# Gate products of a hybrid layer: high and low part of the frames as one moving operand of 512 columns

## The chip, the cores and the metric

The kernel runs as one program on the 8 cores of one Trainium2 chip. Each core takes 264 of the 2112 rows (64 decode rows, then 2048 prompt rows) and recomputes by itself what it needs of the rows before its own, so no core waits for another. The metric is the device time of the slowest core in microseconds, a median over runs; beside it stands one profiled execution with its trace.

## The reference, cut to what matters

One layer is computed: HGRN2 gated linear recurrence, then a SwiGLU channel mixer, both on RMS-normed inputs with a residual.

```python
h = _rmsnorm(x, norm_mix[layer])
q, f, i, g = jnp.split(h @ w_in, [nk, 2 * nk, 2 * nk + HG_HEADS * HG_DV], axis=-1)
fg = lb + (1.0 - lb) * jax.nn.sigmoid(f)          # forget gates, 8 heads of 128
k = 1.0 - fg
logf = jnp.log(fg)
# state <- diag(fg) state + k^T i, row by row (in chunks); o = q state
o = _rmsnorm(o, out_gain) * silu(g) @ w_out
x = x + o
gate, up = jnp.split(_rmsnorm(x, norm_ffn) @ w_gu, 2, axis=-1)
x = x + (silu(gate) * up) @ w_down
```

The other mixers' states are passed through unchanged.

## The kernel before

Every product is made in three parts, since one fp32r operand holds only the high part of an fp32 value: high x high, high weights x low frames, low weights x high frames, all summed in one PSUM bank (the helper `three`).

**First stage, the gate products.** The rows ahead of a core's own are taken in 7 blocks b of 256 rows (NB), in reversed order of time. For each block and each of 8 feature tiles m there is a product J = 8b + m (`forget`, 56 in all): 8 contraction tiles k, three matmuls of 256 columns each, into the first 256 columns of a bank. Five banks take turns (F_BANK), so product J waits only for the bank of J - 5 to be read (`fn_ready`). Then, per product:

- VectorE (`normed`) multiplies the bank by the row factors of the block, `rstd_pre`, into `fn[:, J % 2]`; ScalarE takes its sigmoid; VectorE (`decay`) rescales it to the forget gate and scans it with a running product into `cum[:, J % 2]`, starting from `carry`.
- GpSimd (`decayed_keys`) takes differences of neighbours of `cum` into `k_dec` and copies its last column to `carry`, which raises `carry_ready`.
- TensorE turns the keys of product J - 5 after product J (`turn_keys`, two transposes), and ScalarE copies them from PSUM to `kraw`, scaled (`keep_keys_turned`).

VectorE's program for J is: `normed(J)`, in some products two slices of the next block's `x_low`, then `decay(J - 1)`; behind J = 45 to 48 it combines keys and in the last block it splits keys and frames. ScalarE's program for J is: `sigmoid(J)`, two slices of `x_high`, a square of frames, or the column factors (`column_ln`, `column_exp`, `lay_factors`), which need another activation table, then `keep_keys_turned`, then in one product of a block `keep_factors`. `spread_factors` is a matmul that lays a block's factors over the partitions after the products in SPREAD_AFTER.

The next block's frames are split as they come: ScalarE writes the high part (`x_pre_hi`), VectorE the rest (`x_pre_lo`), double-buffered by block. The forget weights are loaded and split piece by piece ahead of the first 8 products, after WARM matmuls on ones.

**After it.** Key sums (`key_sums`, 49 steps of 12 matmuls of 512 columns: 7 products of a fast matrix multiplication of frames and keys) make the state ahead of the own rows; then own forget gates, queries, values and state, scores and outputs, the output projection, gate and up products of the channel mixer (`gate_up_products`), and the down products. Each engine's order is written out by hand, with semaphores.

Of the kernel before, what the change touches and what calls it, by code (L numbers as in the profile page):

```python
# [75 lines left out]
GU_FIRST = 2  # L76
WARM = 20

# [17 lines left out]

SPREAD_AFTER = (3, 10, 14) + tuple(KT * b + 5 for b in range(2, BLOCKS - 1))
OWN_X_AT, PIECES_AT, OWN_NORM_AFTER = 41, 43, 46
# [58 lines left out]
def hybrid_layer(nc, x_pre, x_own, x_tok, w_all, small, state_in, y_t, state_mid, state_end,  # L157
# [72 lines left out]

    x_pre_hi = then("x_pre_hi", [P, 2, KT, TB], F32R, start=region_m, end=region_m_end)
    x_pre_lo = then("x_pre_lo", [P, 2, KT, TB], F32R)
    kt_hi = [then("kt_hi_even", [P, HALF_T, HALF], F32R, start=region_w, end=region_x), None]
# [76 lines left out]
    xsq_ready, ssq_ready, norm_done = sem("xsq_ready"), sem("ssq_ready"), sem("norm_done")  # L310
    ln_done, rstd_ready = sem("ln_done"), sem("rstd_ready")
    f_done, fn_ready, sig_ready, f_ready, scan_ready = sem("f_done"), sem("fn_ready"), sem("sig_ready"), sem("f_ready"), sem("scan_ready")
    k_dec_ready, carry_ready = sem("k_dec_ready"), sem("carry_ready")
# [100 lines left out]
    with nc.Block() as block:  # L414

        @block.tensor
        def _(pe):
# [21 lines left out]
            def forget(b, m):  # L439

                J = KT * b + m
                if J >= len(F_BANK):
                    pe.wait_ge(fn_ready, J - len(F_BANK) + 1)
                for k in range(KT):
                    if b == 0 and k == 0:

                        pe.wait_ge(wf_lo_ready, m + 1)
                    if m == 0:

                        pe.wait_ge(x_lo_ready, KT * b + k + 1)  # L450
                    mm = three(bank[F_BANK[J % len(F_BANK)]][:, 0:NB], wf_hi[:, m, tile(k)], wf_lo[:, m, tile(k)],
                               x_pre_hi[:, b % 2, k, 0:NB], x_pre_lo[:, b % 2, k, 0:NB], k == 0, k == KT - 1)
                mm.then_inc(f_done, 1)
# [321 lines left out]
            for k in range(KT):  # L775

                pe.wait_ge(h2_lo_ready, k + 1)
                for n in range(GU_FIRST):
                    if k == 0:
                        gate_up_starts(n)  # L780
                    gate_up_products(n, k)
            for n in range(GU_FIRST, 2 * FT):
                gate_up_starts(n)
# [25 lines left out]
        def _(act):  # L809
# [23 lines left out]
            def x_high(b, k):  # L833
# [3 lines left out]
                elif k == 0:  # L837
                    act.wait_ge(x_loaded, 16 * b)
                    if b > 1:

                        act.wait_ge(f_done, KT * (b - 1))
                act_fn(x_pre_hi[:, b % 2, k, 0:NB], x_raw[:, k * NB:(k + 1) * NB], ACT.Copy, scale=gmix[:, k:k + 1]).then_inc(x_hi_ready, 1)

# [39 lines left out]
            def own_norm():  # L883
# [3 lines left out]
                act.wait_ge(ln_done, 1)  # L887
                act_fn(rstd[:], rstd[:], ACT.Exp, scale=-0.5).then_inc(rstd_ready, 1)

            def sigmoid(J):  # L890
# [74 lines left out]
            for k in range(KT):  # L965
                x_high(0, k)
            forget_weights_high(1)
            square_frames(0, 0)
            forget_weights_high(2)
            square_frames(0, 1)  # L970
# [5 lines left out]
            forget_weights_high(4)  # L976
            act_fn(table_load[:, 2:3], eps[:], ACT.Sigmoid)
            keep_factors(0)
            forget_weights_high(5)
            for J in range(KT * BLOCKS):  # L980
# [18 lines left out]
                if b == BLOCKS - 1 and m >= KT - AHEAD:  # L999
                    frames_high(m - (KT - AHEAD))  # L1000
                if step == "row":
                    keep_factors(b + 1)
# [32 lines left out]
            for m in range(KT - 1):  # L1035
                after_piece(m)
                if m == KT - 2:
                    for d in range(KT // 2):
                        scale_sums(2, d)

# [93 lines left out]
            y_high(7)  # L1134
            for h in range(2, HEADS - 1):
                after_piece(3 * KT + h)


            for m in range(KT):

                act.wait_ge(x1_ready, m + 1)
                act_fn(h2_hi[:, m], x1[:, m], ACT.Copy, scale=gffn[:, m:m + 1]).then_inc(h2_hi_ready, 1)
                square(1, m, x1[:, m])
            after_piece(4 * KT - 1)
            after_piece(4 * KT)
# [34 lines left out]
        def _(dve):  # L1180
# [17 lines left out]
            def x_low(b, k):  # L1198

                dve.wait_ge(x_hi_ready, KT * b + k + 1)  # L1200
                if b < BLOCKS:
                    hi, lo, src = x_pre_hi[:, b % 2, k, 0:NB], x_pre_lo[:, b % 2, k, 0:NB], x_raw[:, k * NB:(k + 1) * NB]
                else:
# [4 lines left out]
            def normed(b, m):  # L1208
# [6 lines left out]
                if J >= 2:  # L1215
                    dve.wait_ge(scan_ready, J - 1)
                nc.vector.tensor_tensor(fn[:, J % 2], bank[F_BANK[J % len(F_BANK)]][:, 0:NB], rstd_pre[:, b % 2], ALU.mult).then_inc(fn_ready, 1)

# [174 lines left out]
            for m in range(KT):  # L1393
                own_normed(m)
                split_lo(RING + m)
                if m >= 1:
                    own_gates(m - 1)
            own_gates(KT - 1)

# [11 lines left out]
            for m in range(KT):  # L1411
                query(m)
                after_piece(m)
                if 1 <= m <= 4:
                    gate_sums(2 * m - 2)
                    gate_sums(2 * m - 1)
                if m in (5, 6):
                    for d in (2 * (m - 5), 2 * (m - 5) + 1):
                        add_first_product(2, d)
            dve.wait_ge(gcum_ready, HEADS)  # L1420
# [177 lines left out]
            for m in range(KT):  # L1598
                dve.wait_ge(out_done, m + 1) if m < KT - 1 else dve.wait_ge(pieces_done, done(P_OUT + KT - 1))
                nc.vector.tensor_tensor(x1[:, m], bank[m][:, 0:TB], x1[:, m], ALU.add).then_inc(x1_ready, 1)  # L1600
                if m >= 1:
                    h2_low(m - 1)
            h2_low(KT - 1)
            after_piece(4 * KT - 2)
            after_piece(4 * KT - 1)
# [117 lines left out]
        def _(sp):  # L1723
# [47 lines left out]
            for i in range(1, KT):  # L1771
                stage_piece(i)
                if i <= TILES:
                    load_frames_whole(0, i - 1)
            for b in range(1, BLOCKS):
# [114 lines left out]
```

## Time and profile before

| what | us |
|---|---|
| median of 3 runs | 687.46 (687.44 to 687.97) |
| profiled execution, its own time | 689.58 |
| its span, on the slowest core | 687.9 |
| spans of the 8 cores | 683.8 to 687.9 |
| TensorE busy | 674.7 |
| VectorE, ScalarE, GpSimd busy | 458.8, 395.4, 114.7 |

The profiled execution is one run with a recorder; its span is from the first to the last instruction of the slowest core. Busy time of TensorE counts the time in which at least one matmul is in flight: matmuls overlap, so the pace of a stream is read from the starts of its matmuls and not from their durations.

### The profile page before, as it was taken

The numbers are of one execution on the slowest core, as the hardware profiler recorded it, in microseconds if no ns is written. First come the engines' busy times: TensorE is split into PE (matmuls) and PEld (weight loads), VectorE is DVE, ScalarE is ACT, GpSimd is POOL, SyncE is SP. The second block draws the span as 40 slices with busy tenths as digits, with TensorE's granted clock in tenths as the row PEclk, the third lists the DMA queues.
The fourth block names the chain that finished last, engine by engine and source line by source line (L and its number), as shares of the span: only waits on it lengthen the run. The fifth ranks groups of instructions, "written<-read, shape, count | busy, mean of one in ns | idle before, by whom it ended". The sixth has DMA issues, their size and how long they took to land.

```text
span 687.9 us, 12792 instructions; the slowest of 8 cores (683.8 to 687.9 us)
## 1 busy us (share of the span) xinstructions
PE 674.7 (98%) x5074; PEld 645.4 (94%) x5074; DVE 458.8 (67%) x728; ACT 395.4 (57%) x695; POOL 114.7 (17%) x233
## 2 busy tenths in 40 slices
PE   7899999999999999999999999999999999999998
PEld 7899999999988888888999999999999999999998
DVE  4486866667579786779669687529756666665442
ACT  6679776866376555348585632467665444444331
POOL 1044432234330000004000000000303222221000
PEclk9999999999999999999999999999999999999999
DMA  8723433070028333575444325316567655555671
GB/s 235 247 108 87 124 123 122 3 215 2 2 72 218 108 107 97 145 237 194 127 153 123 96 89 183 127 60 198 172 185 228 181 182 182 182 174 173 185 199 34
DMA packets 31307, 97.68 MB, mean 142 GB/s; under 512 B 3744, under 2 KB 4768, under 8 KB 30176
## 3 DMA queue, kind: packets, MB, share of 16 engines
q1 hardware_dynamic: 30672, 94.76, 45.2%
q0 software_dynamic: 576, 2.10, 1.2%
q8 instruction: 40, 0.66, 0.4%
q14 instruction: 19, 0.16, 0.1%
HBM read 94.46 MB, written 3.18 MB: 142 GB/s over the span
## 4 chain that ended last, share of the span: by engine, by line
PE 82%; DVE 8%; ACT 4%; DMA 2%; issue 2%; POOL 1%; SPq 1%; DVEq 0%; ACTq 0%
PE bank L419 24%; PE bank L420 24%; PE bank L421 24%; PE bank L579 4%; DMA w_stage<-w_all 2%; DVE w_lo L1190 2%; PE bank L461 2%; PE bank L679 1%; PE bank L719 1%; PE bank L564 1%; ACT w_hi L826 1%; DVE cum L1227 1%; PE bank L702 1%; DVE gcum L1409 1%; DVE h_lo L1594 1%
## 5 line engine op out<-in xcount | busy, mean ns | idle before, releaser
L826 ACT ACTIVATE w_hi<-w_raw 128x1024 fp32r<-128x1024 f32 (+1 forms) x108 | 112.1, 1042 | 136.6 <-PE bank L421 101.3
L1190 DVE TENSOR_TENSOR w_lo<-w_raw,w_hi 128x1024 fp32r<-128x1024 f32 (+1 forms) x108 | 130.0, 1207 | 79.1 <-ACT w_hi L826 78.9
L419 PE MATMUL bank<-x_pre_hi,wf_hi 128*128 128x256 f32 x448 | 132.0, 295 | 5.7 <-DVE wf_lo L1184 3.5
L420 PE MATMUL bank<-x_pre_lo,wf_hi 128*128 128x256 f32 x448 | 126.4, 282 | 0.0
L421 PE MATMUL bank<-x_pre_hi,wf_lo 128*128 128x256 f32 x448 | 126.4, 282 | 0.0
L419 PE MATMUL bank<-h_hi,w_hi 128*128 128x264 f32 x352 | 100.7, 286 | 0.7 <-DVE w_lo L1190 0.7
L420 PE MATMUL bank<-h_lo,w_hi 128*128 128x264 f32 x352 | 99.7, 283 | 0.0
L421 PE MATMUL bank<-h_hi,w_lo 128*128 128x264 f32 x352 | 99.7, 283 | 0.0
L419 PEld LDWEIGHTS bank<-x_pre_hi,wf_hi 128*128 128x128 f32 x448 | 85.2, 190 | 6.5 <-DVE wf_lo L1184 3.9
L420 PEld LDWEIGHTS bank<-x_pre_lo,wf_hi 128*128 128x128 f32 x448 | 85.4, 191 | 0.0
L421 PEld LDWEIGHTS bank<-x_pre_hi,wf_lo 128*128 128x128 f32 x448 | 85.1, 190 | 0.0
L419 PEld LDWEIGHTS bank<-h_hi,w_hi 128*128 128x128 f32 x352 | 66.3, 188 | 1.4 <-DVE w_lo L1190 0.9
L420 PEld LDWEIGHTS bank<-h_lo,w_hi 128*128 128x128 f32 x352 | 66.3, 188 | 0.0
L421 PEld LDWEIGHTS bank<-h_hi,w_lo 128*128 128x128 f32 x352 | 66.0, 187 | 0.0
L419 PE MATMUL bank<-x_hi,w_hi 128*128 128x264 f32 x192 | 55.1, 287 | 0.0
L420 PE MATMUL bank<-x_lo,w_hi 128*128 128x264 f32 x192 | 54.4, 283 | 0.0
L421 PE MATMUL bank<-x_hi,w_lo 128*128 128x264 f32 x192 | 54.4, 283 | 0.0
L905 ACT ACTIVATE kraw<-bank,rstd_col 128x128 f32<-128x128 f32 x112 | 34.6, 359 | 34.3 <-PE bank L461 34.3
L419 PE MATMUL bank<-a_hi,w_hi 128*128 128x264 f32 x176 | 50.1, 285 | 0.0
L421 PE MATMUL bank<-a_hi,w_lo 128*128 128x264 f32 x176 | 50.0, 284 | 0.0
L420 PE MATMUL bank<-a_lo,w_hi 128*128 128x264 f32 x176 | 49.7, 282 | 0.0
L1716 POOL TENSOR_TENSOR gate_n<-gate_n,rstd 128x264 f32<-128x264 f32 x22 | 31.3, 1423 | 97.5 <-ACT gate_n L1157 97.5
(216 smaller groups left out, 1617.8 us busy)
## 6 DMA issues: line engine op xcount, KB each, us to landing
w_raw<-w_all SPq DMA_DIRECT2D x100, 512.0 KB, 3.7
xk_raw<-x_tok SPq DMA_DIRECT2D x63, 256.0 KB, 3.9
xt<-x_tok SPq DMA_DIRECT2D x14, 512.0 KB, 8.9
x_raw<-x_pre SPq DMA_DIRECT2D x6, 1024.0 KB, 7.0
w_stage<-w_all SPq DMA_DIRECT2D x8, 512.0 KB, 9.3
w_raw<-w_all SPq DMA_DIRECT2D x8, 384.0 KB, 3.1
x_own_raw<-x_own SPq DMA_DIRECT2D x1, 1056.0 KB, 8.2
x<-x_own SPq DMA_DIRECT2D x1, 1056.0 KB, 9.7
```

The lines of the kernel that those rows point to most:

```text
L419: pe.matmul(out, sta_hi, mov_hi, start=start, stop=False, skip_group_check=loose)
L420: pe.matmul(out, sta_hi, mov_lo, start=False, stop=False, skip_group_check=loose)
L421: return pe.matmul(out, sta_lo, mov_hi, start=False, stop=stop, skip_group_check=loose)
L461: mm = pe.transpose(bank[T_BANK[J % 2]][:, tile(i)], k_dec[:, J % 4, tile(i)], ident[:])
L564: mm = pe.matmul(bank[J % OWN_BANKS][:, S_AT:S_AT + P], m_sum[:, dt, tile(m)], w_raw[:, (P_I + m) % RING, tile(dt)], start=False, stop=dt ...
L579: mm = pe.matmul(bank[G_BANK[m % 2]][:, 0:TB], lo if part == 2 else hi, x_lo[:, i] if part == 1 else x_hi[:, i], start=i == 0 and part == ...
L679: mm = pe.matmul(bank[U_BANK[c][half]][:, tile(s)], kh_tok[p0:p0 + n, g, tile(h)], v_tok[p0:p0 + n, g, tile(h)], start=True, stop=True)
L702: pe.matmul(bank[O_BANK[u]][:, i * frames:(i + 1) * frames], v_tok[0:frames, g, tile(h)], probs, start=i == 0, stop=False, skip_group_chec ...
L826: act_fn(w_hi[:, i % RING, 0:cols], w_raw[:, i % RING, 0:cols], ACT.Copy).then_inc(w_hi_ready, 1)
L905: op = act_fn(kraw[:, 1 - half, t, at:at + P], bank[T_BANK[g % 2]][:, i * P:(i + 1) * P], ACT.Copy, scale=rstd_col[:, t:t + 1])
L1190: nc.vector.tensor_tensor(w_lo[:, i % RING, 0:cols], w_raw[:, i % RING, 0:cols], w_hi[:, i % RING, 0:cols].bitcast(F32), ALU.subtract).the ...
L1716: nc.gpsimd.tensor_tensor(gate_n[:, j % 2], gate_n[:, j % 2], rstd[:], ALU.mult).then_inc(silu_normed, 1)
```

## The change

High and low part of a block become one tile, `x_pre_split`, and a gate product's two matmuls with the high weights become one with a moving operand of 2 x 256 columns, high part into the bank's first half, low part into its second. The third matmul, with the low weights, stays at 256 columns. The halves are added afterwards: ScalarE copies the second half to `cum[:, J % 2]` (`keep_low_part`), VectorE adds it to the first half and then multiplies by the row factors. Around it: 33 warm-up matmuls for 20; four row spreads one product later; a third gate and up piece begun 3 contraction tiles behind the first two; the third set of sums added and scaled in earlier stages; a few splits of weights and loads of frames in another order.

```diff
-WARM = 20
+GU_LAG = 3
+WARM = 33
-SPREAD_AFTER = (3, 10, 14) + tuple(KT * b + 5 for b in range(2, BLOCKS - 1))
+SPREAD_AFTER = (3, 10) + tuple(KT * b + 6 for b in range(1, BLOCKS - 1))
-    x_pre_hi = then("x_pre_hi", [P, 2, KT, TB], F32R, start=region_m, end=region_m_end)
-    x_pre_lo = then("x_pre_lo", [P, 2, KT, TB], F32R)
+    x_pre_split = then("x_pre_split", [P, 2, 2, KT, TB], F32R, start=region_m, end=region_m_end)
+    low_kept, f_summed = sem("low_kept"), sem("f_summed")
# TensorE, forget
-                    mm = three(bank[F_BANK[J % len(F_BANK)]][:, 0:NB], wf_hi[:, m, tile(k)], wf_lo[:, m, tile(k)],
-                               x_pre_hi[:, b % 2, k, 0:NB], x_pre_lo[:, b % 2, k, 0:NB], k == 0, k == KT - 1)
+                    to = bank[F_BANK[J % len(F_BANK)]]
+                    pe.matmul(to[:], wf_hi[:, m, tile(k)], x_pre_split[:, b % 2, :, k, 0:NB], start=k == 0, stop=k == KT - 1, skip_group_check=True)
+                    mm = pe.matmul(to[:, 0:NB], wf_lo[:, m, tile(k)], x_pre_split[:, b % 2, 0, k, 0:NB], start=False, stop=k == KT - 1,
+                                   skip_group_check=True)
# TensorE, gate and up products
-            for n in range(GU_FIRST, 2 * FT):
+                if k == GU_LAG:
+                    gate_up_starts(GU_FIRST)
+                if k >= GU_LAG:
+                    gate_up_products(GU_FIRST, k - GU_LAG)
+            for k in range(KT - GU_LAG, KT):
+                gate_up_products(GU_FIRST, k)
+            for n in range(GU_FIRST + 1, 2 * FT):
# ScalarE
+            def keep_low_part(J):
+
+                act.wait_ge(f_done, J + 1)
+                if J >= 2:
+                    act.wait_ge(carry_ready, J)
+                act_fn(cum[:, J % 2], bank[F_BANK[J % len(F_BANK)]][:, NB:2 * NB], ACT.Copy).then_inc(low_kept, 1)
...
             forget_weights_high(1)
+            forget_weights_high(2)
             square_frames(0, 0)
-            forget_weights_high(2)
             square_frames(0, 1)
...
             act_fn(table_load[:, 2:3], eps[:], ACT.Sigmoid)
+            keep_low_part(0)
             keep_factors(0)
...
+                if J + 1 < KT * BLOCKS:
+                    keep_low_part(J + 1)
                 if step == "row":
                     keep_factors(b + 1)
...
             for m in range(KT - 1):
                 after_piece(m)
-                if m == KT - 2:
-                    for d in range(KT // 2):
-                        scale_sums(2, d)
+                if 1 <= m <= 4:
+                    scale_sums(2, m - 1)
...
-            for h in range(2, HEADS - 1):
+            for h in range(2, HEADS - 2):
                 after_piece(3 * KT + h)
...
                 square(1, m, x1[:, m])
+                if m == 2:
+                    after_piece(4 * KT - 2)
# VectorE, normed
-                nc.vector.tensor_tensor(fn[:, J % 2], bank[F_BANK[J % len(F_BANK)]][:, 0:NB], rstd_pre[:, b % 2], ALU.mult).then_inc(fn_ready, 1)
+                src = bank[F_BANK[J % len(F_BANK)]]
+                dve.wait_ge(low_kept, J + 1)
+                nc.vector.tensor_tensor(fn[:, J % 2], src[:, 0:NB], cum[:, J % 2], ALU.add).then_inc(f_summed, 1)
+                dve.wait_ge(f_summed, J + 1)
+                nc.vector.tensor_tensor(fn[:, J % 2], fn[:, J % 2], rstd_pre[:, b % 2], ALU.mult).then_inc(fn_ready, 1)
# VectorE, own forget gates (was in the query loop, m 5 and 6)
+                if m % 2 == 1:
+                    add_first_product(2, m // 2)
# SyncE, first loads
-                if i <= TILES:
-                    load_frames_whole(0, i - 1)
+                if 2 <= i <= TILES + 1:
+                    load_frames_whole(0, i - 2)
```

## Rows read from the trace of the kernel before

**Rows 1.** The page, parts 1 (busy us, share, instructions) and 4 (the chain).

```profile
PE 674.7 (98%) x5074; PEld 645.4 (94%) x5074; DVE 458.8 (67%) x728; ACT 395.4 (57%) x695; POOL 114.7 (17%) x233
...
PE 82%; DVE 8%; ACT 4%; DMA 2%; issue 2%; POOL 1%; SPq 1%; DVEq 0%; ACTq 0%
```

**Rows 2.** Timeline of TensorE in block 4: start us, us, engine, line, operation, tiles.

```profile
127.57 0.28 PE L420 MATMUL bank<-x_pre_lo,wf_hi 128*128 128x256 f32 x1
...
129.94 0.28 PE L419 MATMUL bank<-x_pre_hi,wf_hi 128*128 128x256 f32 x1
...
130.63 0.28 PE L420 MATMUL bank<-x_pre_lo,wf_hi 128*128 128x256 f32 x1
```

**Rows 3.** Timeline of VectorE in the same block; idle time before in brackets.

```profile
121.31 0.42 DVE L1217 TENSOR_TENSOR fn<-bank,rstd_pre 128x256 f32<-128x256 f32 x1 [1.54 <-PE bank L421]
121.65 0.40 DVE L1223 TENSOR_SCALAR fn<-fn,oml,lb 128x256 f32<-128x256 f32 x1
122.09 0.75 DVE L1227 TENSOR_TENSOR_SCAN cum<-fn,carry,zeros 128x256 f32<-128x256 f32 x1
...
124.71 0.87 DVE L1205 SCALAR_TENSOR_TENSOR x_pre_lo<-x_raw,consts,x_pre_hi 128x256 fp32r<-128x256 f32 x2
125.50 0.41 DVE L1223 TENSOR_SCALAR fn<-fn,oml,lb 128x256 f32<-128x256 f32 x1
```

**Rows 4.** Timeline of GpSimd in the same block.

```profile
122.92 0.19 POOL L1668 TENSOR_TENSOR k_dec<-carry,cum 128x1 f32<-128x1 f32 x1 [2.19 <-DVE cum L1227]
123.06 0.61 POOL L1669 TENSOR_TENSOR k_dec<-cum 128x255 f32<-128x255 f32 x1
123.62 0.19 POOL L1671 COPY carry<-cum 128x1 f32<-128x1 f32 x1
```

**Rows 5.** Timeline of ScalarE in the same block.

```profile
118.97 0.39 ACT L875 ACTIVATE rstd_pre<-bank 128x256 f32<-128x256 f32 x1
...
126.21 1.05 ACT L848 ACTIVATE xt<-xt 128x1024 f32<-128x1024 f32 x1
...
128.17 0.42 ACT L894 ACTIVATE fn<-fn 128x256 f32<-128x256 f32 x1
128.48 0.90 ACT L842 ACTIVATE x_pre_hi<-x_raw,consts 128x256 fp32r<-128x256 f32 x2
129.40 1.28 ACT L854 ACT_TABLE_LOAD   x1
...
133.14 0.61 ACT L905 ACTIVATE kraw<-bank,rstd_col 128x128 f32<-128x128 f32 x2
133.76 1.28 ACT L894 ACT_TABLE_LOAD   x1
```

**Rows 6.** Timeline of TensorE in the key sums.

```profile
229.80 0.39 PE L420 MATMUL bank<-kt_lo_odd,xk_hi 128*128 128x512 f32 x1
...
235.92 0.39 PE L420 MATMUL bank<-kt_lo_even,xk_hi 128*128 128x512 f32 x1
```

**Rows 7.** Timelines of TensorE and VectorE at the start.

```profile
23.68 0.39 PE L419 MATMUL bank<-x_pre_hi,wf_hi 128*128 128x256 f32 x1 [2.40 <-DVE wf_lo L1184]
...
29.29 0.42 DVE L1217 TENSOR_TENSOR fn<-bank,rstd_pre 128x256 f32<-128x256 f32 x1 [2.41 <-ACT rstd_pre L875]
...
31.62 1.21 DVE L1184 TENSOR_TENSOR wf_lo<-w_stage,wf_hi 128x1024 fp32r<-128x1024 f32 x1
```

**Rows 8.** Timelines of VectorE and GpSimd at the end of the gate products.

```profile
187.92 1.20 DVE L1235 TENSOR_TENSOR kt_lo_even<-kraw,kt_hi_even 128x1024 fp32r<-128x1024 f32 x1
...
195.99 0.42 DVE L1217 TENSOR_TENSOR fn<-bank,rstd_pre 128x256 f32<-128x256 f32 x1
...
188.09 1.08 POOL L1668 TENSOR_TENSOR k_dec<-carry,cum 128x1 f32<-128x1 f32 x1 [2.17 <-DVE cum L1227]
```

**Rows 9.** Windows: us, busy us of each engine, granted clock, DMA share, GB/s.

```profile
0.00:30.00 30.00, 23.13 (x150) 22.50 (x151) 11.26 (x24) 18.94 (x31) 1.77 (x13) 0.94 0.82 229
...
325.00:500.00 175.00, 172.98 (x1464) 169.62 (x1463) 122.79 (x206) 101.15 (x148) 9.43 (x13) 1.00 0.43 133
```

More of the change, by code:

```diff
@@ L841, in x_high @@
                         act.wait_ge(f_done, KT * (b - 1))
-                act_fn(x_pre_hi[:, b % 2, k, 0:NB], x_raw[:, k * NB:(k + 1) * NB], ACT.Copy, scale=gmix[:, k:k + 1]).then_inc(x_hi_ready, 1)
+                act_fn(x_pre_split[:, b % 2, 0, k, 0:NB], x_raw[:, k * NB:(k + 1) * NB], ACT.Copy, scale=gmix[:, k:k + 1]).then_inc(x_hi_ready, 1)
             def square_frames(b, i):
@@ L1201, in x_low @@
                 if b < BLOCKS:
-                    hi, lo, src = x_pre_hi[:, b % 2, k, 0:NB], x_pre_lo[:, b % 2, k, 0:NB], x_raw[:, k * NB:(k + 1) * NB]
+                    hi, lo, src = x_pre_split[:, b % 2, 0, k, 0:NB], x_pre_split[:, b % 2, 1, k, 0:NB], x_raw[:, k * NB:(k + 1) * NB]
                 else:
@@ L1416, in _ @@
                     gate_sums(2 * m - 1)
-                if m in (5, 6):
-                    for d in (2 * (m - 5), 2 * (m - 5) + 1):
-                        add_first_product(2, d)
             dve.wait_ge(gcum_ready, HEADS)
@@ L1602, in _ @@
                     h2_low(m - 1)
+                if m == 3:
+                    after_piece(4 * KT - 2)
             h2_low(KT - 1)
-            after_piece(4 * KT - 2)
             after_piece(4 * KT - 1)
```

## The prediction

> **What bounds the kernel now.** I read the page first: TensorE is busy for 674.7 us of a span of 687.9, and the chain of work that ended last is TensorE for 82% [rows 1]. So anything that lets TensorE run without a gap is free, and anything that makes it wait costs its full length. The change sits in the first stage, the 56 gate products J = 0 to 55 (7 blocks b of 8, J = 8b + m), so next I looked at one product there. Its 24 matmuls of 256 columns start 0.1185 us apart (20 intervals from 127.57 to 129.94), and the next product's same matmul comes 3.06 us after the first [rows 2]: 24 x 0.1185 = 2.84, and 0.22 for the two transposes between. There is no gap, so the stage runs at TensorE's pace, 3.06 us a product.
>
> Then the other engines over the same stretch. VectorE multiplies the bank by the row factors, rescales and scans [rows 3]; GpSimd makes the decayed keys from the scan [rows 4]; ScalarE does the sigmoid, splits and copies [rows 5]. Each waits for TensorE in nearly every product and is late by less than the five banks allow.
>
> **What the change does there.** A product becomes 8 matmuls of 512 columns and 8 of 256. 512 columns are seen in the key sums: 27 intervals from 229.80 to 235.92, 0.2267 us each [rows 6]. So two of 256 become one of 512 for 2 x 0.1185 - 0.2267 = 0.0103 us less; 448 of them give 4.6 us if TensorE still sets the pace. New TensorE time of a product: 8 x (0.2267 + 0.1185) + 0.22 = 2.98 us. The trace has no moving operand in two pieces of 256; I take the 512 row, and the other bound is no gain (two of 256).
>
> The Trainium skill prices this otherwise: in "TensorE: Matmul & The Clock Gate", section "Back-to-back issue gap", an isolated warm matmul takes columns over 2.4 GHz plus 2.5 ns, by which I estimate that a merge saves only the 2.5 ns, 1.1 us in all. The rows above give 4.6, and neither matters if the next part is right.
>
> The price is paid elsewhere. ScalarE now copies the low half of the bank out (keep_low_part), VectorE adds it to the other half, waits for itself, then multiplies. The copy goes into cum[:, J % 2], the buffer that the scan of product J fills later and that GpSimd reads last. So keep_low_part(J) waits for carry_ready J, which GpSimd raises at the end of decayed_keys(J - 2). And scan(J - 2) stands in VectorE's program behind normed(J - 1), which waits for keep_low_part(J - 1). That closes a ring with one product per turn:
>
> keep_low(J+1) on ScalarE, add(J+1), multiply(J+1), rescale(J), scan(J) on VectorE, decayed_keys(J) on GpSimd, keep_low(J+2).
>
> Before, nothing in VectorE's part waited for the GpSimd work of the product just scanned, so the ring was open. Behind the waiting copy on ScalarE stand the next sigmoid, the splits of x and the copies of the turned keys; behind VectorE's wait stands everything it does. One turn, from rows:
> - the copy 0.39 (the same shape, bank to SBUF, as the row factors' copy at 118.97 [rows 5]);
> - add 0.42 and a wait of VectorE for itself 0.04, then 0.34 from the multiply's start to the rescaling's (121.31 to 121.65; both inputs of the multiply in SBUF, which the two subtractions of x in 0.87 bound to about the same);
> - rescale 0.40, own wait 0.04, scan 0.75 (121.65 to 122.84) [rows 3];
> - decayed_keys from 122.92 to the end of the carry copy at 123.81, 0.89 [rows 4];
> - three crossings between engines: the one seen, scan end to GpSimd, is 122.84 to 122.92, 0.08; I take 0.08 for each, with 0.03 and 0.13 as bounds.
>
> Sum 3.51 us. Where VectorE also splits two slices of x (4 products of a block in the first six blocks), 125.50 - 124.71 = 0.79 more: 4.30. Both exceed 2.98, so the ring sets the pace and TensorE waits, in turn_keys, for GpSimd's keys.
>
> ScalarE closes a second ring: multiply end, crossing 0.08, sigmoid to next start 0.31 (128.17 to 128.48), its other work, turned keys about 0.51 (the row's 0.62 less the overlap of neighbours), copy, crossing, add, own wait, multiply 0.39 + 0.08 + 0.42 + 0.04 + 0.42 = 1.35: 2.25 plus the other work [rows 5]. With two splits (0.80, the row's 0.90 less such an overlap) and a square (1.05, with the read of its accumulator some 1.14, my estimate) that is 4.19; with two splits (0.92, 128.48 to 129.40) and the column factors with both table loads (129.40 to 133.14, 3.74) it is 6.91, the one place where it is far longer; with the sigmoid's reload (1.28) and splits about 4.3.
>
> A block of the middle five, m = 0 to 7: 4.19, 4.30, 6.91, 4.30, 4.30 and three of 3.51 make 34.5 us, where TensorE's pace makes 24.5.
>
> **The sum over the stage.** It begins, as before, when the first row factors arrive: VectorE's first multiplication starts at 29.29 [rows 7]. Add, own wait and multiply end at 30.2. Block 0: four turns of 4.30, one of 6.1 (factors without splits), three of 3.51 make 33.8; the first turn has no buffer to wait for (-0.9), two weight splits of 1.21 [rows 7] fall into the ring (+2.3), the row factors come behind the last copy (+0.2): 35.4, so product 8 is multiplied at 65.6. Five blocks, 172.7: product 48 at 238.3. Seven turns of 3.51, 24.6: product 55 at 262.9. VectorE also combines keys behind scans 44 to 47 and splits keys and frames behind 52 to 54, and such a subtraction holds GpSimd up: the one at 187.92 took 1.20, and GpSimd's 0.19 subtraction beside it 1.08 [rows 8], 0.9 lost. Three whole combinations, one half, one split of keys and two of frames: 4 x 0.9 + 3 x 0.4 = 4.8. Product 55 is multiplied at 267.7. Before it ended at 195.99 + 0.42 = 196.41 [rows 8]. The key sums follow behind it in the same order in both. Difference: +71.3 us.
>
> **The other edits.** 13 more warm-up matmuls, the weights loaded ahead of the frames' second piece, the reordering of ScalarE's start: TensorE's first three products only reach a 2.40 us wait for weights at 23.68 [rows 7], and the ring starts at 29.29 on the row factors, so warm-up is hidden by that; without this cover it would cost what it exceeds the 2.40. The frames' later arrival delays the row factors by up to 2 us, and TensorE at a higher clock by then gives back up to 1: I take +1. The row spread moved one product later is needed only by the next block's first product, two behind, and TensorE is that far ahead: nothing; one turn per block (some 3.5) if not. The third sums and their scaling moved into the forget products of the own rows, GU_LAG and the earlier splits can at most remove TensorE's idle time between 325 and 500, 175.00 - 172.98 = 2.0 us [rows 9]: I take -1. Together 0, from -3 to +2.
>
> So the profiled execution, 687.9 us of span and 689.58 in all, becomes 689.6 + 71.3 = 760.9. The runs shown have a median 2.1 us lower: **759 us**. A crossing of 0.03 or 0.13 moves 55 turns by 3 x 0.05 each, 8 us; an add or multiply off by 0.1 moves it 5 to 11; starts and block 0 some 3. The forecast's own range is 740 to 780.
>
> **Rivals.**
> 1. TensorE stays the bound (not slower). If the copy found its buffer free, that is if GpSimd's carry for J - 2 were ready before TensorE ended product J, the turn would be hidden as long as it stays under 2.98 us. Then 4.6 us less of matmuls and 1 of the rest: 687.5 - 5.6, about 682. For it speaks that GpSimd is busy for 17% only [rows 1] and that VectorE waits for TensorE now. Against it: it would need the 3.51 to be over by 18% and the 4.30 by 44%, in rows that are steady. Chance 0.06.
> 2. The clock falls and stays low. TensorE now idles 0.5 to 3.9 us in each turn. After gaps such as the 2.40 us wait at 23.68 the granted clock of the first 30 us is 0.94, while it is 1.00 between 325 and 500, where it hardly idles [rows 7, 9]. At the lower of its levels (1.2 GHz instead of 2.4) a product takes twice 2.98, 5.96, more than any turn but one. If that held for all 56: 24 + 56 x 5.96 = 358 for the stage's end, +161: some 849. Against it: TensorE is then busy without a gap, which is when the first stage had full clock; and it runs several products ahead of the ring, so a few slow ones cost nothing. Chance 0.05 that it costs over 20 us.
> The Trainium skill ("TensorE: Matmul & The Clock Gate", section "A second HAM failure mode: psum-queue depth-cycling") warns of this pattern, small idle times between groups that make the clock swing; the trace shows it only at the start.
> 3. The ring holds, but rows overlap better than summed (crossings of 0.03, add and multiply closer): turns of 3.1 and 3.9, about 736. Chance 0.10. Or worse (GpSimd held up in every turn by VectorE's reads, 0.2 more): 780 to 795, 0.09.
>
> Forecast 0.70. The range 738 to 780 keeps the forecast and the near part of 3. Slower by over 0.2% (1.4 us, about what a measurement of this kernel can tell from no change): 0.93; within it 0.01; faster 0.06.
>
> **What would show it.** Idle time of TensorE ahead of the transposes (L461's counterpart), released by GpSimd's keys, some 70 us, near none before; ScalarE's copy waiting for the carry copy; one product every 3.5 to 4.3 us, 7 where the table loads stand; block length 34.5; matmuls of 512 columns 0.227 apart; stages after the key sums unchanged within 2 us. Wrong if the block length stays near 24, if the clock in the stage is well below 1, or if the copy waits for TensorE.

## The result, and the profile after

The kernel with the change takes 762.61 us (median of 6 runs, lowest 761.41); the kernel before, run beside it, 687.79. The ratio is 1.1086, interval 1.1069 to 1.1102: slower by 11%. The forecast was 759, with a range of 738 to 780. The profiled execution took 761.41 us against 760.9 in the sum. One run of each, and some runs and cores of the kernels below, took longer at a lower granted clock; they are left out of the ratio and from here on, which makes the two medians 762.03 and 687.65 and leaves one run of some kernels and of one only six cores.

The page of the kernel with the change: its first line, part 1 (busy us, share, instructions) and part 4 (the chain), as in [rows 1].

```profile
span 759.7 us, 12121 instructions; the slowest of 8 cores (757.6 to 759.7 us)
...
PE 699.0 (92%) x4652; PEld 638.4 (84%) x4652; DVE 478.2 (63%) x784; ACT 415.6 (55%) x751; POOL 112.4 (15%) x233
...
PE 65%; DVE 12%; ACT 9%; issue 7%; POOL 3%; DMA 2%; SPq 1%; DVEq 0%; ACTq 0%
```

TensorE has 448 gate matmuls fewer (13 for warm-up more) and is still busy for 24.3 us more, in a span 71.8 us longer. The chain that ended last was 82% TensorE before; now VectorE, ScalarE and GpSimd together hold 24% of it. No engine became full: the time is in waits between them. One whole turn shows them all (timeline of VectorE, ScalarE and GpSimd together, TensorE's rows left out; columns as in [rows 3]).

```profile
192.41 0.38 ACT L904 ACTIVATE cum<-bank 128x256 f32<-128x256 f32 x1 [2.00 <-POOL carry L1695]
...
192.92 0.42 DVE L1239 TENSOR_TENSOR fn<-bank,cum 128x256 f32<-128x256 f32 x1 [1.57 <-ACT cum L904]
...
193.38 0.42 DVE L1241 TENSOR_TENSOR fn<-fn,rstd_pre 128x256 f32<-128x256 f32 x1
...
193.72 0.41 DVE L1247 TENSOR_SCALAR fn<-fn,oml,lb 128x256 f32<-128x256 f32 x1
...
194.17 0.75 DVE L1251 TENSOR_TENSOR_SCAN cum<-fn,carry,zeros 128x256 f32<-128x256 f32 x1
...
195.00 0.19 POOL L1692 TENSOR_TENSOR k_dec<-carry,cum 128x1 f32<-128x1 f32 x1 [2.69 <-DVE cum L1251]
...
195.14 0.61 POOL L1693 TENSOR_TENSOR k_dec<-cum 128x255 f32<-128x255 f32 x1
...
195.70 0.18 POOL L1695 COPY carry<-cum 128x1 f32<-128x1 f32 x1
...
195.97 0.38 ACT L904 ACTIVATE cum<-bank 128x256 f32<-128x256 f32 x1 [1.20 <-POOL carry L1695]
...
196.49 0.42 DVE L1239 TENSOR_TENSOR fn<-bank,cum 128x256 f32<-128x256 f32 x1 [1.57 <-ACT cum L904]
```

Read it as a circle. ScalarE's copy starts 0.09 us after GpSimd's carry copy ends (195.88 to 195.97); VectorE's add starts 0.13 after the copy ends (192.79 to 192.92); GpSimd starts 0.08 after the scan ends. Each engine's idle time names the one ahead of it, and from add to add it is 3.57 us. No instruction of the circle waits for TensorE in this turn, and at each change of engine the next one starts only behind the end of the one ahead. From the add to the scan VectorE's own rows follow one another.

The wait table of the same run (engine, line, what it waited for: us, times, longest us) names the same circle over the whole stage in its first three lines; the last four are the waits of the transposes and, as PEld, of the weight loads ahead of them ("issue" names nobody):

```profile
POOL k_dec L1692 <- DVE cum L1251: 212.3, 55, 31.9
...
DVE fn L1239 <- ACT cum L904: 97.0, 52, 4.1
...
ACT cum L904 <- POOL carry L1695: 48.6, 40, 2.8
...
PE bank L464 <- ACT kraw L921: 30.4, 22, 3.9
PEld bank L464 <- issue: 26.9, 20, 4.2
...
PEld bank L464 <- POOL k_dec L1693: 18.1, 13, 2.5
...
PE bank L464 <- POOL k_dec L1693: 5.5, 5, 2.2
```

VectorE's rows that mark the stage (its timeline): the multiplications of J = 24, 32 and 55.

```profile
134.58 0.42 DVE L1241 TENSOR_TENSOR fn<-fn,rstd_pre 128x256 f32<-128x256 f32 x1
...
169.32 0.43 DVE L1241 TENSOR_TENSOR fn<-fn,rstd_pre 128x256 f32<-128x256 f32 x1
...
268.55 0.42 DVE L1241 TENSOR_TENSOR fn<-fn,rstd_pre 128x256 f32<-128x256 f32 x1
```

A block, from J = 24 to 32, is 34.74 us, where the kernel before had 24.9 (J = 32 to 40, 121.31 in [rows 3] to 146.21). The last multiplication ends at 268.97, before at 196.41 [rows 8]: 72.6 us later. From its start to that of the last write of y_out it is 488.36 us, before 489.16. So all of the loss, and 0.8 us more, lies in the gate products. These profiles are of two cores that began at different times, so the stage is better compared by its length, from the start of the first multiplication by the row factors to that of the last: 239.6 to 239.9 us on the eight cores of the changed kernel, 166.7 to 168.2 on those of the kernel before.

Windows of the kernel with the change (columns as in [rows 9]), two blocks of the gate products and a later stage:

```profile
101.00:136.00 35.00, 27.26 (x134) 22.77 (x132) 18.83 (x41) 20.61 (x52) 7.03 (x24) 0.85 0.17 61
136.00:171.00 35.00, 27.34 (x148) 22.70 (x146) 18.70 (x41) 21.12 (x54) 7.09 (x25) 0.95 0.17 60
...
325.00:400.00 75.00, 75.00 (x333) 62.07 (x332) 60.24 (x83) 41.86 (x68) 9.17 (x10) 1.00 0.52 162
```

TensorE now idles a fifth of a block, and the granted clock there is 0.85 to 0.95; where it does not idle it is 1.00. The two blocks differ by 0.10 in the clock and take the same time, a first sign that the clock does not set it.

### The profile page after: what moved, and what is told of

Read it like the earlier page. It is cut to its first block, busy times and chain, and to the rows that moved or that the text cites. A ratio compares the mean times of both kernels' runs of the same rounds, so it can differ in the third digit from the quotient of the medians.

```text
span 759.7 us, 12121 instructions; the slowest of 8 cores (757.6 to 759.7 us)
## 1 busy us (share of the span) xinstructions
PE 699.0 (92%) x4652; PEld 638.4 (84%) x4652; DVE 478.2 (63%) x784; ACT 415.6 (55%) x751; POOL 112.4 (15%) x233
## 4 chain that ended last, share of the span: by engine, by line
PE 65%; DVE 12%; ACT 9%; issue 7%; POOL 3%; DMA 2%; SPq 1%; DVEq 0%; ACTq 0%
PE bank L420 18%; PE bank L422 18%; PE bank L421 18%; DVE cum L1251 4%; PE bank L582 3%; DVE fn L1239 3%; ACT cum L904 2%; DVE fn L1247 2%; DMA xt<-x_tok 2%; DVE x_pre_split L1225 2%; PE bank L567 1%; POOL k_dec L1692 1%; PE bank L453 1%; ACT L863 1%; ACT x_pre_split L851 1%
## 5 line engine op out<-in xcount | busy, mean ns | idle before, releaser
L453 PE MATMUL bank<-x_pre_split,wf_hi 128*128 128x512 f32 x448 | 179.9, 436 | 7.0 <-DVE x_pre_split L1225 4.1
L454 PE MATMUL bank<-x_pre_split,wf_lo 128*128 128x256 f32 x448 | 132.6, 296 | 0.0
L453 PEld LDWEIGHTS bank<-x_pre_split,wf_hi 128*128 128x128 f32 x448 | 92.2, 206 | 29.4 <-DVE x_pre_split L1225 4.0
L454 PEld LDWEIGHTS bank<-x_pre_split,wf_lo 128*128 128x128 f32 x448 | 92.4, 206 | 0.0
L1239 DVE TENSOR_TENSOR fn<-bank,cum 128x256 f32<-128x256 f32 x56 | 23.8, 425 | 101.4 <-ACT cum L904 97.0
L464 PE MATMUL bank<-ident,k_dec 128*128 128x128 f32 x112 | 23.9, 297 | 35.9 <-ACT kraw L921 30.4
L464 PEld LDWEIGHTS bank<-ident,k_dec 128*128 128x128 f32 x112 | 13.9, 149 | 47.0 <-issue 26.9
L910 ACT ACTIVATE fn<-fn 128x256 f32<-128x256 f32 x56 | 23.4, 418 | 50.5 <-DVE fn L1241 50.4
L420 PE MATMUL bank<-kt_hi_even,xk_hi 128*128 128x512 f32 x112 | 45.7, 408 | 5.5 <-DVE xk_lo L1267 5.5
```

Of the source, the lines that this page charges most:

```text
L420: pe.matmul(out, sta_hi, mov_hi, start=start, stop=False, skip_group_check=loose)
L453: pe.matmul(to[:], wf_hi[:, m, tile(k)], x_pre_split[:, b % 2, :, k, 0:NB], start=k == 0, stop=k == KT - 1, skip_group_check=True)
L454: mm = pe.matmul(to[:, 0:NB], wf_lo[:, m, tile(k)], x_pre_split[:, b % 2, 0, k, 0:NB], start=False, stop=k == KT - 1, skip_group_check=True)
L464: mm = pe.transpose(bank[T_BANK[J % 2]][:, tile(i)], k_dec[:, J % 4, tile(i)], ident[:])
L910: act_fn(to[:, J % 2], to[:, J % 2], ACT.Sigmoid).then_inc(sig_ready, 1)
L1239: nc.vector.tensor_tensor(fn[:, J % 2], src[:, 0:NB], cum[:, J % 2], ALU.add).then_inc(f_summed, 1)
```

## The experiments

**The product undone, the other edits kept.** Three matmuls of 256 columns again, no copy, no add.

```diff
-                    pe.matmul(to[:], wf_hi[:, m, tile(k)], x_pre_split[:, b % 2, :, k, 0:NB], start=k == 0, stop=k == KT - 1, skip_group_check=True)
-                    mm = pe.matmul(to[:, 0:NB], wf_lo[:, m, tile(k)], x_pre_split[:, b % 2, 0, k, 0:NB], start=False, stop=k == KT - 1, skip_group_check=True)
+                    mm = three(to[:, 0:NB], wf_hi[:, m, tile(k)], wf_lo[:, m, tile(k)],
+                               x_pre_split[:, b % 2, 0, k, 0:NB], x_pre_split[:, b % 2, 1, k, 0:NB], k == 0, k == KT - 1)
-                    keep_low_part(J + 1)
-                nc.vector.tensor_tensor(fn[:, J % 2], src[:, 0:NB], cum[:, J % 2], ALU.add).then_inc(f_summed, 1)
```

> The gate product undone: three matmuls of 256 columns into one half of the bank, no copy, no add; all other edits of the change kept. Ring theory: the whole loss goes, and what is left is the other edits alone: 685 to 689 us (predicted 687.5 less or plus the 1 to 2 us at the start and between 325 and 500). Rival (the other edits cost something too): over 690.

689.18 us, 0.2 above what was expected; ratio 1.0021 (1.0003 to 1.0039) to the kernel before, 687.33 beside these runs. The warm-up, the loads, the spreads and the third sums cost 1.4 us together by this ratio, with bounds of 0.2 and 2.7. The stage is 166.7 us long again.

**The product alone, in the kernel before.** The diff of the product and its tiles, everything else as before.

```diff
-    x_pre_hi = then("x_pre_hi", [P, 2, KT, TB], F32R, start=region_m, end=region_m_end)
-    x_pre_lo = then("x_pre_lo", [P, 2, KT, TB], F32R)
+    x_pre_split = then("x_pre_split", [P, 2, 2, KT, TB], F32R, start=region_m, end=region_m_end)
+            keep_low_part(0)
+                    keep_low_part(J + 1)
```

> The kernel before with the gate product's edit alone (one operand of 512 columns, copy, add), none of the other edits. Ring theory: the loss is the product's, and the other edits cost 1 to 2 us as three_again showed, so 759 to 763 us. Rival (the other edits make it worse together with the ring, by the later row spread or the other order of loads): under 755.

762.64 us in one run, 762.03 for the whole change. One run can't place the 1.4 us, but its trace has the stage at 239.6 to 239.8 us on all eight cores, as with the whole change. Together with the last kernel that leaves no room for another edit: the loss is the product's.

**The merge undone, the hand-over kept.** Two matmuls of 256 columns, one into each half of the bank, for the one of 512; copy, add and waits stay.

```diff
-                    pe.matmul(to[:], wf_hi[:, m, tile(k)], x_pre_split[:, b % 2, :, k, 0:NB], start=k == 0, stop=k == KT - 1, skip_group_check=True)
+                    pe.matmul(to[:, 0:NB], wf_hi[:, m, tile(k)], x_pre_split[:, b % 2, 0, k, 0:NB], start=k == 0, stop=False, skip_group_check=True)
+                    pe.matmul(to[:, NB:2 * NB], wf_hi[:, m, tile(k)], x_pre_split[:, b % 2, 1, k, 0:NB], start=False, stop=k == KT - 1, skip_group_check=True)
```

> The 512 columns cut back into two matmuls of 256, high part into the first half of the bank and low part into the second, so that copy, add and the ring stay. TensorE's product goes from some 2.98 to 3.06 us, still under the shortest turn of 3.57. Ring theory: no change against the changed kernel, 762 us within 1.5. Rival (TensorE's matmuls or its lower clock set the pace): about 4 to 9 us slower.

761.22 to 767.82 us in three runs, ratio 1.112 (1.1066 to 1.1174). The changed kernel's 1.1086 lies inside this interval, but the runs scatter too much to tell no change from the lower end of the rival's 4 to 9 us. The trace can tell. VectorE's multiplications of J = 24 and 32 in it:

```profile
135.19 0.42 DVE L1242 TENSOR_TENSOR fn<-fn,rstd_pre 128x256 f32<-128x256 f32 x1
...
169.94 0.42 DVE L1242 TENSOR_TENSOR fn<-fn,rstd_pre 128x256 f32<-128x256 f32 x1
```

The block is 34.75 us and the stage 239.6 to 239.9, the same as with the merge. TensorE has 448 matmuls more and a granted clock of 0.90 in both windows shown above, and the stage does not get longer: neither TensorE's work nor its clock is on the path.

**A buffer of its own for the low half.** The copy goes to `low` instead of `cum`, so that it waits for the add two products back and no longer for GpSimd.

```diff
+    low = then("low", [P, 2, NB], start=xsq_at, end=ssq_at)
                 if J >= 2:
-                    act.wait_ge(carry_ready, J)
-                act_fn(cum[:, J % 2], bank[F_BANK[J % len(F_BANK)]][:, NB:2 * NB], ACT.Copy).then_inc(low_kept, 1)
+                    act.wait_ge(f_summed, J - 1)
+                act_fn(low[:, J % 2], bank[F_BANK[J % len(F_BANK)]][:, NB:2 * NB], ACT.Copy).then_inc(low_kept, 1)
```

> The copy goes into two buffers of its own instead of cum, and waits only for the add two products back, not for GpSimd. Ring theory: the ring through scan and GpSimd is open, the shorter one through ScalarE's own program (copy, add, multiply, sigmoid, splits, keys, next copy) is left: 4.1 us in the two products with a square, 6.9 in the one with table loads, 3.3 behind it, and otherwise TensorE's 2.98 or somewhat less where it has run ahead: a block of 28 to 30.4 against 34.7, in all 720 to 735 us. Rival (the length of the added work itself, not the buffer, sets the pace): 755 to 763.

718.09 us, 2 below what was expected; ratio 1.0446 (1.0423 to 1.0469): some 44 us come back by one buffer. VectorE's timeline in that kernel, from the multiplication of J = 24 to that of J = 32, with three turns between:

```profile
116.37 0.43 DVE L1243 TENSOR_TENSOR fn<-fn,rstd_pre 128x256 f32<-128x256 f32 x1
...
130.98 0.42 DVE L1241 TENSOR_TENSOR fn<-bank,low 128x256 f32<-128x256 f32 x1 [4.11 <-ACT low L906]
...
139.56 0.42 DVE L1241 TENSOR_TENSOR fn<-bank,low 128x256 f32<-128x256 f32 x1 [0.26 <-ACT low L906]
...
141.82 0.42 DVE L1241 TENSOR_TENSOR fn<-bank,low 128x256 f32<-128x256 f32 x1 [0.26 <-ACT low L906]
...
144.07 0.42 DVE L1241 TENSOR_TENSOR fn<-bank,low 128x256 f32<-128x256 f32 x1 [0.26 <-ACT low L906]
...
144.53 0.42 DVE L1243 TENSOR_TENSOR fn<-fn,rstd_pre 128x256 f32<-128x256 f32 x1
```

The block is 28.16 us. What is left is the second ring of the prediction, through ScalarE's program: 2.25 us where ScalarE has nothing else between (141.82 to 144.07), which is the prediction's own 2.25, and still a wait of 4.11 where the table loads stand ahead of the copy.

**The copy ahead of ScalarE's other work.** As the last, and `keep_low_part(J + 1)` moved to the front of the turn.

```diff
             for J in range(KT * BLOCKS):
+                if J + 1 < KT * BLOCKS:
+                    keep_low_part(J + 1)
                 sigmoid(J)
...
-                if J + 1 < KT * BLOCKS:
-                    keep_low_part(J + 1)
```

> As own_buffer, and ScalarE copies the low half of product J + 1 ahead of the sigmoid of J, so that no turn of ScalarE's program lies between two copies. Ring theory: both rings are open, TensorE sets the pace again at 2.98 us a product: 680 to 688 us, and the granted clock of the stage is back near 1. Rival (ScalarE and VectorE together have too much work): over 700.

694.49 and 697.25 us, ratio 1.0119 (1.0082 to 1.0157): another 22 us come back, but the kernel stays some 8 slower than before (6 to 11 by the interval), where it was expected level or better. The timelines of VectorE and TensorE in that kernel show why the merge does not pay even here. VectorE, from the multiplication of J = 24 to that of J = 32, with one product in whole:

```profile
107.31 0.45 DVE L1243 TENSOR_TENSOR fn<-fn,rstd_pre 128x256 f32<-128x256 f32 x1
...
119.63 0.42 DVE L1241 TENSOR_TENSOR fn<-bank,low 128x256 f32<-128x256 f32 x1 [1.70 <-ACT low L906]
...
123.75 0.42 DVE L1241 TENSOR_TENSOR fn<-bank,low 128x256 f32<-128x256 f32 x1
124.21 0.57 DVE L1243 TENSOR_TENSOR fn<-fn,rstd_pre 128x256 f32<-128x256 f32 x1
124.70 0.40 DVE L1249 TENSOR_SCALAR fn<-fn,oml,lb 128x256 f32<-128x256 f32 x1
125.14 0.75 DVE L1253 TENSOR_TENSOR_SCAN cum<-fn,carry,zeros 128x256 f32<-128x256 f32 x1
125.98 0.42 DVE L1241 TENSOR_TENSOR fn<-bank,low 128x256 f32<-128x256 f32 x1
...
131.00 0.46 DVE L1243 TENSOR_TENSOR fn<-fn,rstd_pre 128x256 f32<-128x256 f32 x1
```

TensorE, the first and the last of 8 pairs of one product:

```profile
132.36 0.28 PE L456 MATMUL bank<-x_pre_split,wf_lo 128*128 128x256 f32 x1
...
134.81 0.28 PE L456 MATMUL bank<-x_pre_split,wf_lo 128*128 128x256 f32 x1
```

A pair of 512 and 256 columns takes 2.45 / 7 = 0.350 us where it sets its own pace, three of 256 took 0.3555 (3 x 0.1185): 0.0055 saved a pair, 2.5 us over 448. VectorE's product takes 2.23 us without a gap (123.75 to 125.98), and about 3.0 with two splits of x, where the kernel before took 1.77 (70.98 to 72.75) and 2.63, so it can hardly catch up where it is once late. From J = 24 to 40 the blocks are as short as before's or shorter (107.31 to 131.00, 23.7). By the multiplications' starts on core 6, of which both profiles are, the kernel is 3.6 us behind at J = 0, 9.1 at J = 16, 9.6 at J = 40, 12.0 at J = 48 and 8.5 at J = 55. So 4.9 us are lost in the stage: they are made in the first blocks (in J = 0 to 2 the weights are split too) and in block 5, where keys are combined, and some of them come back in the last block. The 3.6 ahead of the stage are not the hand-over's: core 6 begins later than the other seven in both profiles (32.85 against 26.7 to 30.3, before 29.29 against 25.3 to 27.0), and what the other edits add there is taken up below the table.

**x splits behind the scan.** In the changed kernel, VectorE's splits moved out of the ring, behind the scan.

```diff
-                for k in x_in_slot(J):
-                    x_low(b + 1, k)
                 if J >= 1:
                     decay(J - 1)
+                for k in x_in_slot(J):
+                    x_low(b + 1, k)
```

> The changed kernel, with VectorE's two splits of x behind rescale and scan of the product before instead of ahead of them; the same instructions. If only VectorE's order counts, the 0.79 us leave the ring: three turns of a block become 3.57 or 4.08 for 4.36, some 12 us in all: about 750 us. Rival, read from the subtraction that held GpSimd's next one for 1.08 us: the splits, with two inputs in SBUF, now run beside GpSimd's decayed_keys and hold that up for about as long, so the ring keeps its length: 758 to 763 us, and GpSimd's first operation of such a turn lasts 0.5 to 0.9 us instead of 0.19.

755.51 us in one run, and a stage of 233.2 to 233.4 us on all eight cores for 239.7: 6.5 of the 12 us come back that were expected, so neither expectation was met. The rest stays, as GpSimd's and VectorE's timelines on core 1 show. GpSimd, beside a split and without one:

```profile
183.11 0.34 POOL L1692 TENSOR_TENSOR k_dec<-carry,cum 128x1 f32<-128x1 f32 x1 [2.69 <-DVE cum L1251]
183.41 0.86 POOL L1693 TENSOR_TENSOR k_dec<-cum 128x255 f32<-128x255 f32 x1
...
187.09 0.19 POOL L1692 TENSOR_TENSOR k_dec<-carry,cum 128x1 f32<-128x1 f32 x1 [2.69 <-DVE cum L1251]
187.23 0.61 POOL L1693 TENSOR_TENSOR k_dec<-cum 128x255 f32<-128x255 f32 x1
```

VectorE, the splits that ran beside the first pair, between two adds:

```profile
181.03 0.42 DVE L1239 TENSOR_TENSOR fn<-bank,cum 128x256 f32<-128x256 f32 x1 [1.21 <-ACT cum L904]
...
182.94 0.86 DVE L1225 SCALAR_TENSOR_TENSOR x_pre_split<-x_raw,consts,x_pre_split 128x256 fp32r<-128x256 f32 x2
185.01 0.42 DVE L1239 TENSOR_TENSOR fn<-bank,cum 128x256 f32<-128x256 f32 x1 [1.20 <-ACT cum L904]
```

The split left VectorE's leg of the ring and lengthened GpSimd's: the two subtractions took 1.16 us from start to end instead of 0.75. The turn is 3.98 (181.03 to 185.01), between 3.57 and 4.36.

**The multiplication on GpSimd.** As the copy-first kernel, with the row factors applied by GpSimd, to shorten VectorE's product.

```diff
-                nc.vector.tensor_tensor(fn[:, J % 2], fn[:, J % 2], rstd_pre[:, b % 2], ALU.mult).then_inc(fn_ready, 1)
+                nc.gpsimd.tensor_tensor(fn[:, J % 2], fn[:, J % 2], rstd_pre[:, b % 2], ALU.mult).then_inc(fn_ready, 1)
```

> As copy_first, with the multiplication by the row factors moved from VectorE to GpSimd. copy_first was left at 694 us because VectorE has 2.23 us of work in a product without splits and 3.02 in one with, against TensorE's 3.02, and cannot catch up after ScalarE's table loads. If that is the reason, VectorE has 1.8 and 2.6 now, TensorE sets the pace: 686 to 690 us. Rival (GpSimd, at 1.5 us a product and held up by VectorE, becomes the slow one): 694 or more.

Six of its cores span 694.0 to 697.7 us, those of the copy-first kernel 689.5 to 695.5: no gain but a loss, as its rival expected. The timeline of both engines on core 1 shows what it turned into (TensorE's rows left out):

```profile
123.41 0.74 POOL L1717 TENSOR_TENSOR fn<-fn,rstd_pre 128x256 f32<-128x256 f32 x1
123.45 1.25 DVE L1249 TENSOR_TENSOR_SCAN cum<-fn,carry,zeros 128x256 f32<-128x256 f32 x1
```

VectorE's scan takes 1.25 us beside GpSimd's multiplication instead of 0.75. In these products that takes back what VectorE was spared (0.49, from the start of the multiplication at 124.21 to the rescaling at 124.70 in the copy-first kernel): its product is 2.27 us, where it was 2.23. The stage is 6.0 us longer than in the copy-first kernel, and about half of that has another cause: behind J = 7 GpSimd issues transfers (55.63 to 59.92 on core 1), a multiplication stands behind them in its program, and VectorE idles for 3.08 us.

**The rescaling on ScalarE.** As the copy-first kernel, with oml and lb applied by ScalarE behind the sigmoid.

```diff
+                    act_fn(fn[:, J % 2], fn[:, J % 2], ACT.Identity, bias=lb[:, m:m + 1], scale=oml[:, m:m + 1]).then_inc(f_ready, 1)
-                nc.vector.tensor_scalar(fn[:, J % 2], fn[:, J % 2], oml[:, m:m + 1], lb[:, m:m + 1], ALU.mult, ALU.add).then_inc(f_ready, 1)
```

> As copy_first (694.5 us in its undisturbed run), with the rescaling behind the sigmoid moved from VectorE to ScalarE, which leaves GpSimd as it was. If VectorE's 2.23 and 3.02 us of work a product are what is left of the loss, it catches up at 1.8 and 2.6 behind ScalarE's table loads, and the time falls to 686 to 690 us. Rival (ScalarE's own work, 20.4 us of a block of 24.8 in copy_first, is then too much: some 3.5 us more, against TensorE's 24.2): no gain, 692 to 697.

704.87 us, ratio 1.0257 (1.0238 to 1.0275): 9 worse than copy-first, and beyond its rival's 692 to 697 too. (ScalarE also waits once at the start for the factors to be ready, which costs nothing: the first multiplication starts at 27.6 on the median core, in the copy-first kernel at 28.1.) Its windows (columns as in [rows 9]):

```profile
66.00:91.00 25.00, 21.84 (x127) 18.54 (x126) 16.46 (x34) 24.56 (x61) 8.68 (x26) 1.00 0.25 92
91.00:116.00 25.00, 24.83 (x147) 21.46 (x146) 16.46 (x33) 24.27 (x60) 8.05 (x24) 1.00 0.23 85
```

ScalarE is busy for 24.4 of 25 us, where the copy-first kernel had 21 and VectorE 21. VectorE is relieved to 16.5, and ScalarE is the bound in its place.

All kernels side by side, the stage as the median of the eight cores of each profile:

| kernel | stage, us | time, us |
|---|---|---|
| before | 166.7 | 687.3 |
| product undone, other edits kept | 166.7 | 689.2 |
| the change | 239.7 | 762.0 |
| product alone | 239.6 | 762.6 |
| merge undone | 239.7 | 765.0 |
| buffer of its own | 193.8 | 718.1 |
| copy first | 171.6 | 695.9 |
| x splits behind the scan | 233.2 | 755.5 |
| multiplication on GpSimd | 177.6 | |
| rescaling on ScalarE | 182.5 | 704.9 |

So the some 75 us to the kernel before fall into about 44 for the ring through GpSimd's carry (45.9 in the stage), 22 for the copy's place in ScalarE's program (22.2 in the stage), and 8 for the rest. The first two are shown by undoing them one after the other. Of the rest 4.9 lie in the stage. Another 2 or so lie ahead of it and belong to the other edits, as far as one profile each can tell: the first multiplication starts at 28.1 in the copy-first kernel and 28.3 with the product undone, but at 25.6 with the product alone and 25.8 before (medians of eight cores). That the 4.9 are VectorE's longer product is argued from its rows and not shown: of the two kernels that were to relieve VectorE one made its scan longer and put work behind GpSimd's transfers, the other made ScalarE the bound. None of the versions beats the kernel before.

## Why the prediction was right, and which steps missed

- **The ring sets the pace: shown.** Taking GpSimd out of it gave back some 44 us; rival 1 (TensorE stays the bound) needed a turn below 2.98 us, and in the changed kernel only the first turn, which has no buffer to wait for, is (2.66); all others take 3.56 or more.
- **The time.** 759 predicted, 762.6 measured. The forecast took 2.1 us off the profiled execution, since the runs before lay that much lower; here the profiled execution was one of the two lowest, and that is most of the 3.6. Its own agreement, 761.41 with 760.9, is partly luck: the end of the stage came 1.3 later than summed, and what follows took 0.8 less than before.
- **The turn, 3.51 predicted, 3.57 measured; with two splits 4.30 and 4.36.** Copy 0.38, add 0.42, rescaling 0.41, scan 0.75 and GpSimd's 0.88 came as summed. The term that was mis-sized is the crossing from ScalarE to VectorE: 0.13, not 0.08.
- **The ring through ScalarE.** The turn with the squares: 4.19 predicted, 4.08 measured. The one with the table loads: 6.91 predicted, 6.90 measured (adds at 177.30 and 184.20). ScalarE's timeline of that turn:

```profile
178.54 0.89 ACT L851 ACTIVATE x_pre_split<-x_raw,consts 128x256 fp32r<-128x256 f32 x2
179.45 1.28 ACT L863 ACT_TABLE_LOAD   x1
...
181.06 1.28 ACT L869 ACT_TABLE_LOAD   x1
...
183.69 0.38 ACT L904 ACTIVATE cum<-bank 128x256 f32<-128x256 f32 x1
184.09 1.28 ACT L910 ACT_TABLE_LOAD   x1
```

- **Block and stage.** 34.5 predicted, 34.74 measured; product 8's multiplication ended at 65.18 (65.6), the last one's at 268.97 (267.7). So the stage was 0.4 us early at product 8, by a start that was 0.8 earlier than summed, and lost 1.7 in the 47 turns behind it: some 0.2 in each of the middle blocks by the crossing, less what the square's turn gave back, the crossing again in the last seven turns, and 0.34 in one turn that was not priced. That turn, in block 1, took 4.70 instead of 4.36 (adds at 68.38 and 73.08): GpSimd issues transfers there until 71.57 and begins its subtraction 0.42 us behind the scan instead of 0.08. The 4.8 us for GpSimd held up came as summed: 2.7 in block 5, where the keys are combined (37.42 us, 204.08 to 241.50, for 34.74), and 2.1 in the last seven turns.
- **TensorE's saving, 4.6 us predicted: wrong in size.** At its own pace the pair takes 0.350, not 0.345, so 2.5 us. It never counted, since TensorE waits. The estimate by the Trainium skill's rule ("TensorE: Matmul & The Clock Gate", section "Back-to-back issue gap") had been 1.1, so the measured 2.5 lies between it and the 4.6.
- **"TensorE waits for GpSimd's keys, some 70 us idle": the step that failed, in part.** `turn_keys` waits for the keys and for ScalarE's copies of earlier turned keys, which stand in ScalarE's in-order program behind the waiting copy; the prediction named the keys alone. In the weight loads' rows the keys end 18.1 us of the idle time ahead of the transposes (13 times), and 26.9 us (20 times) name nobody; the matmuls behind them name ScalarE's copies (30.4 us, 22 times) far ahead of the keys (5.5, 5 times). So the copies ended more of it than the keys. TensorE's idle time is 759.7 - 699.0 = 60.7 us, before 13.2: 47.5 more, not 70. The rest of the added time went into a lower granted clock: from the first multiplication to the end of the last TensorE is busy for 188.4 us at a mean clock of 0.90, before for 165.6 at 1.00, and 188.4 x 0.90 is 170, by estimate about the same work.
- **The clock, rival 2.** The prediction named a clock well below 1 in the stage as a sign of being wrong, and argued that TensorE would be busy without a gap as soon as it slowed. The clock lay at 0.85 to 0.95 in every block, so that argument failed, and the sign was badly chosen: it did not stay at its lower level, and it cost nothing, since with 448 matmuls more the stage was as long. The Trainium skill's warning ("TensorE: Matmul & The Clock Gate", section "A second HAM failure mode: psum-queue depth-cycling") names small idle times that make the clock swing between its levels; a mean between the two levels in every block agrees.
- **The other edits, 0 with -3 to +2: measured +1.4**, inside the bounds.

## What to carry to other kernels

When a hand-over is put into a buffer that other engines use, follow it to whoever frees that buffer, and on through the programs of the engines that wait: if the way comes back to the hand-over, the length of that turn is the new pace, however idle every engine on it is. A saving of 0.0055 us on each of 448 matmuls can't pay for an added copy, add and two hand-overs per product on engines that already follow closely. If such a hand-over is needed, give it a buffer of its own and place it ahead of the work that the consumer does not wait for: here these two steps gave back some 66 of 75 us.

## What the runs showed of the hardware

- VectorE and GpSimd hold each other up in either direction: GpSimd's first subtraction 0.19 to 0.34 and the second 0.61 to 0.86 us beside VectorE's splits, VectorE's scan 0.75 to 1.25 beside GpSimd's multiplication. The prediction had counted only the first kind, from [rows 8]. The Trainium skill ("SBUF — State Buffer", section "Who interferes with whom") says that a VectorE instruction with two inputs in SBUF contends with GpSimd's reads; these rows agree, and the scan, whose inputs `fn` and `zeros` lie in SBUF, behaves as such an instruction.
- The same multiplication of VectorE took 0.42 us when it ran alone and 0.57 beside GpSimd's subtractions (120.09 and 124.21 in the copy-first kernel), so VectorE's tighter packing, which brought the two side by side, made its own instruction longer.
- With TensorE idling in every turn the granted clock lay at 0.85 to 0.95 in the blocks, and came back to 1.00 in those of the copy-first kernel, where it idled for about a twentieth of a block (107 to 131: busy 22.79 of 24 us).
